# The prompt's output projection inside the last cache steps, and the norm's factor behind the projections

## The diff under test

The head of the attention: the projections no longer read normed x. ScalarE writes `hq` (x times the query norm's gain) beside the squares, VectorE writes `hk` (x times the keys' and values' gain); the reciprocal root of the mean square is taken per token and multiplied in behind the projections, as a scale of the squares, of the per-head factors and of the values. The tail: four of the prompt's heads run in step 5 and four in step 6, with two buffers for scores and probabilities; the prompt's output projection, its residual, squares and logits run as four columns in step 7 and four in step 8. Behind step 8 the samples' eight columns are projected on their own. The output weights lie in slots 4 and 5 and are loaded ahead of the last values; the loads of the second layer's first experts wait for other semaphores.

```diff
-PROMPT_HEADS = [(), (), (), (), (), (0, 1), (2, 3), (4, 5), (6, 7)]
+PROMPT_HEADS = [(), (), (), (), (), (0, 1, 2, 3), (4, 5, 6, 7), (), ()]
+WO_STEPS = (7, 8)
...
-        W_O = (1, 0)
+        W_O = (4, 5)
...
                 if layer == 0:
                     sp.wait_ge(a_out, KT)
+                    load(0, DOWN0[layer], down, FT)
+                    load(1, GATE_ODD[layer], gate, KT)
                 else:
                     sp.wait_ge(pv_out, NS)
-                load(0, DOWN0[layer], down, FT)
-                if layer == 1:
-                    sp.wait_ge(wo_out, KT)
-                load(1, GATE_ODD[layer], gate, KT)
+                    load(1, GATE_ODD[layer], gate, KT)
+                    sp.wait_ge(part_out, 4)
+                    load(0, DOWN0[layer], down, FT)
...
-                    (s_made, 26, load_v, 7, 0), (pv_out, 6, load_v, 7, 1),
-                    (pv_out, 6, load_w_o, 0, 0), (s_made, 28, load_w_o, 0, 1)):
+                    (s_made, 26, load_w_o, 0, 0), (pv_out, 6, load_w_o, 0, 1),
+                    (pv_out, 6, load_v, 7, 0), (s_made, 28, load_v, 7, 1)):
...
+                    if n == 1:
+                        nc.scalar.activation(hq[:, k, :], xT[:, k, :], ACT.Copy, scale=gains[:, G_B, k:k + 1])\
+                            .then_inc(hq_made, 1)
...
+            def attention_out(j):
+
+                if j == 0:
+                    pe.wait_ge(po_kept, H)
+                if j >= 2:
+                    pe.wait_ge(wo_added, j - 1)
+                for h in range(H):
+                    if j == 0 and h % 4 == 0:
+                        arrived(pe, "w_o", W_O[h // 4])
+                    last = mm(PB[j % 2][:, 0:NP_TOK], slot(W_O[h // 4], 4)[:, h % 4, j * P:(j + 1) * P], aT[:, h, 0:NP_TOK],
+                              start=(h == 0), stop=(h == H - 1))
+                last.then_inc(wo_out, 1)
+                if j:
+                    sum_and_route(1, sqM, j - 1)
...
+                if s in WO_STEPS:
+                    attention_out(4 * (s - WO_STEPS[0]))
                 pe.wait_ge(pm_made, s)
                 wait_for(pe, att_made, s - 1)
                 tr(PB[5][0:H, 128:256], pmx, ident).then_inc(pm_turned, 1)
+                if prompt:
+                    prompt_logits(prompt[1])
+                if s in WO_STEPS:
+                    attention_out(4 * (s - WO_STEPS[0]) + 1)
...
+                if s in WO_STEPS:
+                    attention_out(4 * (s - WO_STEPS[0]) + 2)
                 pe.wait_ge(rs_made, s)
                 mm(PB[5][:, 264:272], ones, rsum, start=True, stop=True).then_inc(den_out, 1)
+                if s == NS:
+                    attention_out(KT - 1)
...
+                if s == WO_STEPS[0]:
+                    attention_out(3)
+                if s == NS:
+                    sum_and_route(1, sqM, KT - 1)
+                    pe.wait_ge(hx_made, HX + 2 * KT)
+                    turn_tile(0)
...
-            def norm_attention():
-
-                dve.wait_ge(moe_done, KT)
-                normed(1, [(hq, G_B), (hk, G_KV)])
-            moe(0, norm_attention)
+            def open_attention():
+
+                for k in range(KT):
+                    dve.wait_ge(moe_done, k + 1)
+                    v.tensor_scalar(hk[:, k, :], xT[:, k, :], gains[:, G_KV, k:k + 1], None, ALU.mult).then_inc(h_made, 1)
+                dve.wait_ge(ss_out, 2)
+                v.tensor_copy(lgT[0:32, :], PB[2][0:32, 0:T]).then_inc(lgT_made, 1)
+                dve.wait_ge(rms_made, 2)
+                v.reciprocal(rstd_tok[:, :], rms_tok[:, :]).then_inc(rstd_made, 1)
...
                 link(v.reciprocal(rs_u[:, u % 2, :], rms_u[:, u % 2, :]))
+                link(v.tensor_scalar(rs_u[:, u % 2, :], rs_u[:, u % 2, :], rstd_tok[:, t:t + 1], None, ALU.mult))
```

Behind step 8, on TensorE:

```diff
             pe.wait_ge(att_made, NS + 1)
-            pe.wait_ge(po_kept, H)
+            for half in range(2):
+                for h in range(H):
+                    c = h % 4
+                    last = mm(PB[4 + half][32 * c:32 * c + 32, :], aT[:, h, T - 32:T],
+                              slot(W_O[h // 4], 4)[:, c, 512 * half:512 * (half + 1)],
+                              start=(h < 4), stop=(h >= 4), tile_position=(0, 32 * c))
+            last.then_inc(part_out, 1)
...
-                last.then_inc(wo_out, 1)
-                if j >= 2:
-                    sum_and_route(1, sqM, j - 2)
-                    turn_h(1, j - 2)
+            last.then_inc(wo_out, 1)
+            pe.wait_ge(wo_added, KT + 1)
+            for k in range(KT):
+                mm(PB[2][0:NS, 2 * by_token + 32:2 * by_token + 32 + NGRP + NE], xT[:, k, NP_TOK:T], wr[:, 1, k, :],
+                   start=(k == 0), stop=(k == KT - 1))
```

More of the change, by code:

```diff
@@ L254, in program @@
         aT = region(2112, H, T)
-        s3 = region(0, 3 * P)
-        p3 = region(384, 3 * P)
+        s3, p3 = ([region(off, 3 * P) for off in two] for two in ((0, 1152), (384, 1536)))
         pT3 = region(768, 3 * P)
@@ L264, in program @@
         hm = region(14840, 1)
-        mx3, rs3, ri3 = region(14842, 2), region(14844, 2), region(14846, 2)
+        mx3, rs3, ri3 = ([region(off + i, 2) for off in (14842, 15112)] for i in (0, 2, 4))
         own, own_w, vTs = region(14848, H, NS), region(14912, H, NS), region(14976, H, NS)
@@ L289, in rows_of, with row_bank @@
             return dr[:, 4 * half:4 * half + 4, :], PB[4 + half][:, :].rearrange("q (k p) -> q k p", k=4)
-        def row_bank(t, half):
-            return PB[4 + 2 * t + half] if t < 2 else PB[(3, 0)[half]]
+        def row_bank(l, t, half):
+            return PB[(((4, 5), (6, 7), (3, 0)), ((6, 7), (0, 3), (4, 5)))[l][t][half]]
         def v_bank(j):
@@ L834, in keep_values @@
                 act.wait_ge(unit_out, u + 1)
-                nc.scalar.activation(vrows[:, t, 512 * half:512 * (half + 1)], PB[u % 2][:, :], ACT.Copy).then_inc(vr_kept, 1)
+                nc.scalar.activation(vrows[:, t, 512 * half:512 * (half + 1)], PB[u % 2][:, :], ACT.Copy,
+                                     scale=rstd_tok[:, t:t + 1]).then_inc(vr_kept, 1)
             keep_parts(0, (PB[4], PB[5]))
@@ L874, in _ @@
                     exp_prompt(prompt[0])
+                    exp_prompt(prompt[1])
+                if s == 7:
+                    act.wait_ge(k_stored, 80)
+                    act.wait_ge(stored, 64)
+                    square_prompt(0)
+                    square_prompt(1)
+                elif s == 8:
+                    square_prompt(3)
+                    square_prompt(4)
+                    square_prompt(5)
                 if s == 3:
@@ L879, in _ @@
                         act.wait_ge(sum_out, 3)
-                        nc.scalar.activation(v_s[0:NS, 512 * half:512 * (half + 1)], PB[1 + half][0:NS, :], ACT.Copy)\
+                        nc.scalar.activation(v_s[0:NS, 512 * half:512 * (half + 1)], PB[1 + half][0:NS, :], ACT.Copy,
+                                             scale=rstd_tok[0:NS, 2:3])\
                             .then_inc(vs_kept, 1)
@@ L893, in _ @@
                     keep_pT(prompt[0])
-                for h in prompt[1:]:
-                    exp_prompt(h)
+                    exp_prompt(prompt[2])
+                    keep_po(prompt[0])
+                    scale_prompt(prompt[1])
+                if s == 7:
+                    square_prompt(2)
+                elif s == 8:
+                    square_prompt(6)
+                    square_prompt(7)
                 act.wait_ge(pv_out, s)
@@ L910, in _ @@
                 if prompt:
-                    keep_po(prompt[0])
-                for h in prompt[1:]:
+                    exp_prompt(prompt[3])
+                    keep_pT(prompt[1])
+                    keep_po(prompt[1])
+                for h in prompt[2:]:
                     scale_prompt(h)
@@ L936, in sum_square, with turn_sums @@
                 pe.wait_ge(sq_made, KT * n + k + 1)
-                last = mm(PB[2][:, 0:T], ones, sq[:, k, :], start=(k == 0), stop=(k == KT - 1))
+                last = mm(PB[2][0:32, 0:T], ones[:, 0:32], sq[:, k, :], start=(k == 0), stop=(k == KT - 1))
                 if k == KT - 1:
                     last.then_inc(ss_out, 1)
+            def turn_sums():
+                pe.wait_ge(lgT_made, 2)
+                for t, (t0, n) in enumerate(TILES):
+                    last = tr(PB[7][0:n, t * by_token:t * by_token + 32], lgT[0:32, t0:t0 + n], ident[0:32, 0:32])
+                last.then_inc(lg_out, 1)
             def sum_and_route(l, sq, k):
+                n = NP_TOK if l else T
                 pe.wait_ge(sq_made, KT * 2 * l + k + 1)
-                mm(PB[2][0:32, 0:T], ones[:, 0:32], sq[:, k, :], start=(k == 0), stop=(k == KT - 1), tile_position=(0, 0))
+                mm(PB[2][0:32, 0:n], ones[:, 0:32], sq[:, k, 0:n], start=(k == 0), stop=(k == KT - 1), tile_position=(0, 0))
                 if k == 0 and l == 0:
                     pe.wait_ge(wr_made, 2)
```

(87 more changed lines are left out.)

144 lines of the change are left out of this document (87 added, 57 removed).

## The program it belongs to

```python
def moba_mixer(x, pos0, k_all, v_all, norm_g, w_q, q_g, w_o):
    q = (rms_norm(x, norm_g) @ w_q).reshape(bsz, t_len, N_HEADS, HEAD_DIM)
    q = partial_rope(rms_norm(q, q_g), pos0 + ...)
    o = moba_attend(q, pos0, k_all, v_all)
    return o.reshape(bsz, t_len, N_HEADS * HEAD_DIM) @ w_o
...
xp = xp + moba_mixer(xp, 0, k_p, v_p, *b_args)         # 256 prompt tokens, causal
xs = xs + moba_mixer(xs, past, k_all_s, v_all_s, *b_args)   # 8 samples, 1024 cached keys each, in pages
...
xp = xp + hier_moe(xp, *m_args)                        # norm, router, top 2 of 16 experts
xs = xs + hier_moe(xs, *m_args)
```

## The kernel as it stood

| | |
|---|---|
| median of 3 runs | 1010.98 us (1007.17 to 1012.63) |
| the profiled execution | 1010.94 us, span 1009.2 us |
| TensorE busy / VectorE busy / ScalarE busy | 925.3 / 372.9 / 159.9 us |
| mean DMA rate over the span | 324 GB/s |
| values of steps 5, 6, 7, 8 start on TensorE (L1462) | 645.60, 668.61, 691.25, 708.61 us |
| output projection starts (L1498) | 717.59 us |
| first pair of experts of the second layer starts (L1202) | 771.25 us |

### One profiled run, no edit

The page is one execution under the profiler, slowest core; times in us unless marked ns, Lnnn a source line. Parts: engine busy times, 40 slices in busy tenths (PEclk is TensorE's granted clock), DMA queues, the critical chain, the costliest instruction groups (busy, mean ns, idle before and its releaser), DMA issues.

```text
span 1009.2 us, 12482 instructions
## 1 busy us (share of the span) xinstructions
PE 925.3 (92%) x4255; PEld 505.0 (50%) x4255; DVE 372.9 (37%) x1799; ACT 159.9 (16%) x402; POOL 40.8 (4%) x61
## 2 busy tenths in 40 slices
PE   6999999999999989987999989775999999989997
PEld 5888888763444433433344333333674444444333
DVE  2143541022222222214597756788112221222113
ACT  2102001022000000002323220223313000000001
POOL 3000110000000000000000000000000000000000
PEclk9999999999999999999999998766899999999999
DMA  9912648029999999999679999998817989999992
GB/s 360 383 57 93 209 146 332 1 112 412 391 393 419 423 423 421 419 412 392 242 255 342 403 335 400 411 410 350 347 41 277 418 319 422 425 421 418 421 417 77
DMA packets 62783, 326.75 MB, mean 324 GB/s; under 512 B 6188, under 2 KB 6412, under 8 KB 51832
## 3 DMA queue, kind: packets, MB, share of 16 engines
q1 hardware_dynamic: 57392, 312.56, 77.3%
q0 software_dynamic: 4432, 11.10, 3.5%
q10 hardware_dynamic: 896, 2.30, 0.6%
HBM read 323.10 MB, written 6.52 MB: 327 GB/s over the span
## 4 chain that ended last, share of the span: by engine, by line
PE 72%; DMA 13%; DVE 9%; SPq 3%; issue 2%; ACT 2%; ACTq 0%; DVEq 0%; POOLq 0%
PE bank L1202 16%; PE bank L1027 12%; DMA ring<-in_moe_w_gate 10%; PE bank L1234 8%; PE bank L1347 7%; PE bank L1081 6%; PE bank L1178 4%; DVE ring L1808 4%; PE bank L1498 3%; SPq L465 3%; PE bank L1462 2%; DMA h_rows<-arena 2%; PE bank L1364 2%; PE bank L1022 1%; PE bank L1323 1%
## 5 line engine op out<-in xcount | busy, mean ns | idle before, releaser
L1202 PE MATMUL bank<-ring,arena 128*64 128x512 f32 x1024 | 230.8, 604 | 17.0 <-DMA ring<-in_moe_w_gate 14.0
L1202 PEld LDWEIGHTS bank<-ring,arena 128*64 128x64 f32 x1024 | 76.7, 139 | 161.0 <-issue 159.6
L1027 PE MATMUL bank<-arena,ring 128*128 128x264 f32 x512 | 120.4, 393 | 0.1
L1234 PE MATMUL bank<-ring,arena 128*64 128x512 f32 x512 | 113.4, 595 | 2.0 <-ACT arena L761 2.0
L1808 DVE CUSTOM_DVE_ANT_0 ring<-ring,bank 128x128 f32<-128x128 f32 x512 | 110.8, 280 | 8.4 <-PE bank L1364 7.0
L1027 PEld LDWEIGHTS bank<-arena,ring 128*128 128x128 f32 x512 | 96.8, 192 | 16.4
L1712 DVE TENSOR_TENSOR xT<-xT,bank 128x264 f32<-128x264 f32 x128 | 54.2, 428 | 123.2 <-PE bank L1178 122.1
L1347 PE MATMUL bank<-ring,arena 128*128 128x512 f32 x192 | 93.1, 635 | 1.2 <-ACT arena L880 1.2
L1234 PEld LDWEIGHTS bank<-ring,arena 128*64 128x64 f32 x512 | 36.2, 137 | 67.6 <-issue 65.2
L1178 PE MATMUL bank<-arena 128*128 128x264 f32 x256 | 67.1, 399 | 1.8 <-ACT arena L766 1.7
L1347 PEld LDWEIGHTS bank<-ring,arena 128*128 128x128 f32 x192 | 37.2, 202 | 52.5 <-issue 49.5
(11 more groups left out here) (255 smaller groups left out, 787.8 us busy)
## 6 DMA issues: line engine op xcount, KB each, us to landing
ring<-in_moe_w_gate SPq DMA_DIRECT2D x32, 2048.0 KB, 21.2
ring<-in_moe_w_up SPq DMA_DIRECT2D x28, 2048.0 KB, 18.1
ring<-in_moe_w_down SPq DMA_DIRECT2D x28, 2048.0 KB, 16.4
ring<-in_cache_k SPq DMA_DIRECT2D x64, 512.0 KB, 9.1
ring<-in_cache_v SPq DMA_DIRECT2D x64, 512.0 KB, 7.6
ring<-in_a_w_in SPq DMA_DIRECT2D x7, 2048.0 KB, 34.4
ring<-in_a_w_out SPq DMA_DIRECT2D x4, 2048.0 KB, 7.9
ring<-in_moe_w_up SPq DMA_DIRECT2D x8, 1024.0 KB, 9.6
```

The lines of the kernel that those rows point to most:

```text
L1027: return mm(bank[:, 0:T], slot(base + k // 2, 2)[:, k % 2, j * P:(j + 1) * P], hT[:, k, :], start=(k == 0), stop=(k == KT - 1))
L1202: last = mm(bank[64 * e:64 * e + 64, :], hg[:, int(odd), k, CAP * e:CAP * (e + 1)], slot(base + e, KT)[:, k, :], start=(k == 0), stop=(k = ...
L1234: last = mm(PB[4 + half][64 * e:64 * e + 64, :], heT[:, f, CAP * e:CAP * (e + 1)], slot(down[0] + e, FT)[:, f, 512 * half:512 * (half + 1) ...
```

## On the chip

Change in run time: +0.49%.

The changed kernel takes 1015.32 us (median of 8 runs, 1014.66 to 1020.04), the kernel before 1011.19 us beside it: ratio 1.0049, 95% interval 1.0031 to 1.0067. It is slower by half a per cent. The profiled execution took 1020.04 us, 4.7 us above the median of its kernel. Most of that was lost ahead of everything that was changed: in the stretch from 246 to 266 us, in the first mixture of experts, the granted clock is 0.83 instead of 1.00, and the mixture's last pair reaches its scatters (the matmuls that bring the experts' results back to their tokens) at 466.24 us instead of 462.89.

What follows compares the result with a forecast made beforehand. The prediction took TensorE's wait for the norm at the attention's head and the lone output projection at the tail as bounds; gains of 7 to 8 and 8 us, together 16, gave 995 us, 8 times in 10 between 982 and 1008.

Steps and rivals of the forecast that it cites:

- The gain at the end of the cache steps: Tail: 37 us of output projection hidden in steps 5 to 8, less 29 given back, leaves 8 us.
- the part at the attention's head: Attention's head: projections fed from copies made beside the squares, gaining 7 to 8 us, kept because TensorE is full behind.
- TensorE waits for the norm at the attention's head.: Attention's head, first layer: the samples' projections start only after the norm's scaled copies, after 5.69 us of TensorE idleness.
- About 6 us earlier, and 2 more by the clock.: Samples' projections: start about 6 us earlier, another 2 from less slow clock, about 1 back for a DVE link per unit.
- 37 us stand alone behind step 8 and come off.: Tail: the output projection stands alone from 717.59 to 754.91, 37 us, while the weight stream stands still.
- 7 us given back in steps 5 and 6.: Steps 5 and 6: two more heads each lengthen these steps, giving back 7 us of the tail's 37.
- 11 us given back in steps 7 and 8, 33 us of columns into holes of 6 us a step.: Steps 7 and 8: eight columns, about 33 us, go into holes of about 6 us a step; 11 us given back.
- 11 us for the samples' own tail.: Behind step 8: the samples' separate output projection costs 11 us of the tail's 37.
- The stream, which paces the second layer, starts earlier with the first pair.: Second layer: the first pair of experts starts earlier, and the weight stream that paces the layer with it.
- The strongest way to end slower: Four-head steps stretch over 10 us each, columns at half clock, about 25 us more given back: 1020; slower 0.09.

## Afterwards

### Why the prediction was wrong

The prediction was 995 us, 982 to 1008; measured were 1015.32 against 1011.19 (ratio 1.0049, 1.0031 to 1.0067).

**The main cause.** Neither of the two forecast gains exists. The gain at the end of the cache steps, forecast as 8 us, was taken back within them: the four steps that got the projection and the packed heads (four heads each in steps 5 and 6) became 32.9 us longer, the stretch behind them 32.0 us shorter. With that part of the change alone the kernel takes 1011.02 us against 1011.63 (ratio 0.9988, interval 0.9969 to 1.0006). And the part at the attention's head, forecast as a gain of 7 to 8 us, costs about 3: alone it gives 1014.57 against 1011.63 (ratio 1.0036, 1.0011 to 1.0061). Of the 20 us between forecast and result some 10 or 11 are the head's and some 9 the tail's. The head's 3 us are most of the half per cent; the rest lies within the intervals.

**"TensorE waits for the norm at the attention's head."** Wrong, and it was the first step of the argument. The trace before showed an idle time of 5.69 us on TensorE that ended while VectorE was writing the normed copies, and named VectorE as the releaser. With the norm off that path the idle time is 5.70 us, and it begins (475.79) when the last copy for the queries is already written (475.52). With the sums of squares moved behind the end of the branch that holds the mixture of experts, where their data had been ready for microseconds, it is 5.59 us, and the kernel is slower (1020.97 us): the sums now stand alone there, and a second gap of 4.36 us comes on top. So the gap comes with leaving the branch, not with the data. That TensorE waits there for the instructions behind the branch is read from the trace: in each of five kernels a packet of the instruction queue starts 2.4 to 2.9 us ahead of the gap's end. No run took the fetch away.

**"About 6 us earlier, and 2 more by the clock."** Instead the projections start 1.4 us later, counted from the start of the last scatters, the matmuls that bring the experts' results back to their tokens (15.19 us with the head's part alone, 13.78 before). The eight blocks come every 1.20 us instead of every 0.89, and TensorE leaves the branch later. By the trace ScalarE's second pass over each block is not what sets this pace: ScalarE is busy 3.55 of 4.82 us there, TensorE all 4.82, and with the sums moved away ScalarE takes 0.72 us a block for both passes. The sums' weights became 128x32 instead of 128x128; that this makes TensorE slower was not run by itself. Of the 2 us by the clock hardly anything came: behind a gap of the same length the first half of the projections runs at a granted clock of 0.66 (5.41 us for the first half, 3.64 for the second), and from their start to the next matmuls it is 9.07 us instead of 9.29. Up to the opening of step 5 another 2.1 us are lost; there TensorE waits 2.1 us for the first units that it turns, 0.4 before, and VectorE has one more instruction in the chain of each unit. That the extra instruction is the cause of all of these 2.1 us was not shown by itself.

**"37 us stand alone behind step 8 and come off."** Right: 37.8 us of projection are gone from there.

**"7 us given back in steps 5 and 6."** Measured 14.4 (25.56 and 33.55 us, before 22.29 and 22.43). The only rows named for two heads more per step were the busy times of TensorE and VectorE. But a head is a chain of hand overs (scores, maximum, exponent, scaling, transposes, values), and the third and fourth head stand in TensorE's order between the opening of the next step and that step's own work: 10 us ahead of step 6 and 10 ahead of step 7, in which VectorE's keys wait. With the columns put back behind step 8 and the packing kept, the four steps still take 96.2 us instead of 84.5: the packing of the heads alone costs 11.7.

**"11 us given back in steps 7 and 8, 33 us of columns into holes of 6 us a step."** Measured 18.5 (step 7 from 21.82 to 33.81, step 8 from 17.91 to 24.41). The holes were counted as an average over a step in which TensorE waits for single results; the waits of steps 5 and 6 can't take the columns, which need all heads, and step 8 has next to no other work to hide behind. With the columns put back behind step 8 step 7 takes 24.7 us and step 8 12.4, so the columns cost 9.1 and 12.0 in them. In step 7 it seems to be the first column that costs: VectorE waits 11.9 us for it with most of the step's keys still to do, and with three quarters of the matmuls of the other columns left out step 7 gets only 1.5 us shorter. Moving the first column alone was not tried. In step 8, with the same left out, 9.5: there the columns are paid nearly in full. Of TensorE's 26.2 idle us in the four steps, 7.2 were filled. The columns cost 21.1 us in the steps (117.3 less 96.2) instead of 37.8 behind them, a gain of 16.6 (unrounded 37.76 less 21.13), of which the packing takes 11.7.

**"11 us for the samples' own tail."** This was too dear: from the end of step 8 to the first pair of experts it is 21.6 us, and from the end of the projection it was 15.8 before, so 5.8. It is the only error on the kind side. Together: 16.6 less 11.7 less 5.8 leaves a loss of 0.9 at the tail, as the trace has it.

**"The stream, which paces the second layer, starts earlier with the first pair."** It brought nothing: from the first pair of experts to the end it takes 239.2 us, before 238.0, and 238.5 to 240.0 in five others that do all of the work.

**The strongest way to end slower** named the right mechanism, four-head steps that stretch by over 10 us and a low clock. Step 6 did stretch by 11.1 us, step 5 by 3.3. The columns did not run at half clock: the granted clock over them is 0.91 on average in step 7 and 1.00 in step 8. And the clock was the lesser of the two: with the waits filled by idle matmuls the granted clock in steps 5 and 6 rose from 0.74 and 0.60 to 0.86 and 0.84, and the kernel took 1011.33 against 1011.80 for the kernel before, by the medians about 4 us below the whole change. What a fully held clock would give stays open.

### What to carry to other kernels

Work moved into idle time has to be priced wait by wait: which engine's queue it stands in, what stands behind it in that queue, and whether its own inputs exist while the holes do; here 26 us of idle time took up 7. A wait whose named releaser had something ready long before, or whose length stays the same when that releaser is taken away, is a wait for something that the profile doesn't name; after a branch look at the instruction queue's packets. And freeing a step of its work only helps as far as no other work slides into it: step 7 lost its two heads, but two heads of step 6 ran in its first 10 us, and without any column in it it took 24.7 us instead of 21.8.

### What the runs showed of the hardware that was not expected

Where TensorE leaves the branch that holds the first mixture of experts it is idle for 5.59 to 5.70 us in all eight kernels, whether normed copies, copies scaled by the gain alone or squares long ready stand behind it, and code that was moved behind it brought a second gap (4.36 us). With sums of squares of 128x32 instead of 128x128 weights between the scatters, a block of scatter and sum took TensorE 1.20 us instead of 0.89, at full clock; the form of the sums was not changed by itself. Idle 128x128 matmuls in the waits raised the granted clock of step 6 from 0.60 to 0.84 and made the step 1.6 us shorter (33.55 to 31.95 us), although they stand in the same queue as its work.
